# Weight sums of a seven-product scheme by accumulating transfers, in a diffusion trunk of two layers

### Which function is being tuned?

```
def fc_mixer(h, w_in, conv_w, w_out, rows, row_len):
    bsz, L, _ = h.shape
    proj = h @ w_in
    u_a, z_a, b_b, c_b, v_b, z_b = jnp.split(proj, 6, axis=-1)
    ...
    return jnp.concatenate([y_a, y_b], axis=-1) @ w_out
```

### Which lines change?

T1, T2 and T3 are made by transfers. Each of the three slots is first loaded with a quarter (T1 and T3's with B12, T2's with B22; six loads a pair where there were four, counting B11, B21 and B22's own), and then a transfer issued by GpSimd adds a second operand to what the slot holds: B11 from device memory to T1, B22 from device memory to T3, and the finished T1, from SBUF, to T2. T4 stays on VectorE, which no longer forms T3. As a transfer adds only, signs move from the weights to the token sums and to three of the combinations. Waits follow from that; the order of VectorE's other work is kept.

```diff
         def weights_pool(pool, n):
 
-            quarter_wait(pool, n, 0)
-            if n == 2:
-                pool.wait_ge(lo_ready, 3)
-            else:
-                pool.wait_ge(lo_ready, pair_base(n - 1) + T1 + 1)
-            pool.tensor_tensor(qraw[T1], qraw[T3], qraw[B11], ALU.subtract).then_inc(w_sums, 1)
-            quarter_wait(pool, n, 1)
-            pool.wait_ge(w_sums, 2 * n - 3)
-            if n > 2:
-                pool.wait_ge(v_sums, 2 * n - 5)
-            pool.tensor_tensor(qraw[T2], b22_raw[n % 2], qraw[T1], ALU.subtract).then_inc(w_sums, 1)
-        def weights_t4_dve(dve, n):
-
-            dve.wait_ge(w_sums, 2 * n - 2)
+            pool.wait_ge(t_landed, 48 * (n - 1))
+            for slot, kt0, col, summed in ((T1, 0, PAIR_COLS[n][0], t1_summed), (T3, 4, PAIR_COLS[n][1], t3_summed)):
+                pool.dma_start(qraw[slot].rearrange("p (k n) -> p k n", n=P), fc_src[:, kt0:kt0 + 4, col:col + P],
+                               accum_op=ALU.add).then_inc(summed, 16)
+            pool.wait_ge(t1_summed, 16 * (n - 1))
+            pool.dma_start(qraw[T2], qraw[T1], accum_op=ALU.add).then_inc(t2_summed, 16)
+
+        def weights_dve(dve, n):
+
+            dve.wait_ge(t2_summed, 16 * (n - 1))
+            quarter_wait(dve, n, 1)
             if n > 2:
                 dve.wait_ge(lo_ready, pair_base(n - 1) + T4 + 1)
-            dve.tensor_tensor(qraw[T4], qraw[T2], qraw[B21], ALU.subtract).then_inc(v_sums, 1)
-
-        def weights_t3_dve(dve, n):
-            dve.tensor_tensor(qraw[T3], b22_raw[n % 2], qraw[T3], ALU.subtract).then_inc(v_sums, 1)
+            dve.tensor_tensor(qraw[T4], qraw[T2], qraw[B21], ALU.add).then_inc(v_sums, 1)
...
             if n < 23:
-                weights_t4_dve(dve, n + 1)
+                weights_dve(dve, n + 1)
             dve.wait_ge(unit_used, base + T3 + 1)
...
             if n < 23:
-                weights_t3_dve(dve, n + 1)
                 part_lo(dve, n + 1, T2)
...
+        def quarter_load(sp, dst, kt0, col, landed_sem):
+
+            sp.dma_start(dst.rearrange("p (k n) -> p k n", n=P), fc_src[:, kt0:kt0 + 4, col:col + P]).then_inc(landed_sem, 16)
+
+        def slot_wait(sp, n, r):
+
+            sp.wait_ge(lo_ready, pair_base(n - 1) + r + 1 if n > 2 else r // 2 + 1)
+
         def quarter_loads(sp, n):
...
+            left, right = PAIR_COLS[n]
+            slot_wait(sp, n, B11)
+            quarter_load(sp, qraw[B11], 0, left, half_landed[0])
+            slot_wait(sp, n, B21)
+            if n > 2:
+                sp.wait_ge(v_sums, n - 2)
+            quarter_load(sp, qraw[B21], 4, left, half_landed[1])
+            sp.wait_ge(lo_ready, pair_base(n - 2) + B22 + 1 if n > 3 else 4)
+            quarter_load(sp, b22_raw[n % 2], 4, right, half_landed[1])
+            slot_wait(sp, n, T2)
+            quarter_load(sp, qraw[T2], 4, right, t_landed)
+            slot_wait(sp, n, T3)
+            quarter_load(sp, qraw[T3], 0, right, t_landed)
+            slot_wait(sp, n, T1)
+            if n > 2:
+                sp.wait_ge(t2_summed, 16 * (n - 2))
+            quarter_load(sp, qraw[T1], 0, right, t_landed)
```

More of the change, by code:

```diff
@@ L273, in build_step @@
         half_landed = [sem(f"half_landed{k}") for k in range(2)]
-        w_sums, v_sums = sem("w_sums"), sem("v_sums")
+        t1_summed, t2_summed, t3_summed, t_landed, v_sums = (
+            sem("t1_summed"), sem("t2_summed"), sem("t3_summed"), sem("t_landed"), sem("v_sums"))
         s_done, s_hi = sem("s_done"), sem("s_hi")
@@ L892, in quarter_wait @@
         def quarter_wait(eng, n, q):
-            eng.wait_ge(half_landed[q % 2], 32 * (n - 1))
+            eng.wait_ge(half_landed[q % 2], (16, 32)[q % 2] * (n - 1))
         def part_hi(act, n, r):
@@ L903, in part_hi @@
                 quarter_wait(act, n, {B11: 0, B21: 1, B22: 3}[r])
+            elif r in (T1, T2, T3):
+                act.wait_ge({T1: t1_summed, T2: t2_summed, T3: t3_summed}[r], 16 * (n - 1))
             else:
-                act.wait_ge(w_sums if r in (T1, T2) else v_sums, 2 * (n - 2) + {T1: 1, T2: 2, T4: 1, T3: 2}[r])
+                act.wait_ge(v_sums, n - 1)
             act.activation(qhi[r], b22_raw[n % 2] if r == B22 else qraw[r], ACT.Copy).then_inc(hi_ready, 3 if (n, r) == (23, B22) else 1)
@@ L1115, in fourier_first_dve @@
             dve.wait_ge(v_done, 2 * KT)
-            dve.tensor_tensor(S1raw, xT0[:, 0:4, H1], xT0[:, 4:8, H1], ALU.add).then_inc(s_done, 1)
+            dve.tensor_tensor(S1raw, xT0[:, 0:4, H1], xT0[:, 4:8, H1], ALU.subtract).then_inc(s_done, 1)
             dve.wait_ge(act_freed, 1)
@@ L1124, in fourier_first_dve @@
             dve.wait_ge(s_done, 3)
-            dve.tensor_tensor(S4raw, xT0[:, 4:8, H0], S2raw, ALU.subtract).then_inc(s_done, 1)
+            dve.tensor_tensor(S4raw, xT0[:, 4:8, H0], S2raw, ALU.add).then_inc(s_done, 1)
             dve.wait_ge(s_done, 4)
             s_lo_dve(dve, 0)
-            weights_t4_dve(dve, 2)
-            weights_t3_dve(dve, 2)
+            weights_dve(dve, 2)
             s_lo_dve(dve, 1)
@@ L1215, in pair_dve @@
             dve.wait_ge(combined, sums(n, U3))
-            dve.tensor_tensor(dst[:, 1, H1], PS[:, BANK[T1], 0:HALF], u3, ALU.add).then_inc(combined, 1)
-            dve.tensor_tensor(u2, PS[:, BANK[T1], 0:HALF], u2, ALU.add).then_inc(combined, 1)
+            dve.tensor_tensor(dst[:, 1, H1], PS[:, BANK[T1], 0:HALF], u3, ALU.subtract).then_inc(combined, 1)
+            dve.tensor_tensor(u2, PS[:, BANK[T1], 0:HALF], u2, ALU.subtract).then_inc(combined, 1)
             if n < 23:
@@ L1224, in pair_dve @@
             dve.wait_ge(unit_used, base + T4 + 1)
-            dve.tensor_tensor(dst[:, 0, H1], u3, PS[:, BANK[T4], 0:HALF], ALU.subtract).then_inc(combined, 1)
+            dve.tensor_tensor(dst[:, 0, H1], u3, PS[:, BANK[T4], 0:HALF], ALU.add).then_inc(combined, 1)
             if k == "u":
@@ L2144, in _ @@
                 quarter_loads(sp, n)
-            sp.wait_ge(w_sums, 2 * len(PAIRS))
-            sp.wait_ge(v_sums, 2 * len(PAIRS))
+            sp.wait_ge(v_sums, len(PAIRS))
             for v in range(8):
```

### What did one profiled run look like?

The page is one execution under the profiler, slowest core; times in us unless marked ns, Lnnn a source line. Parts: engine busy times, 40 slices in busy tenths (PEclk is TensorE's granted clock), DMA queues, the critical chain, the costliest instruction groups (busy, mean ns, idle before and its releaser), DMA issues.

```text
span 1177.7 us, 19458 instructions
## 1 busy us (share of the span) xinstructions
PE 1087.3 (92%) x6931; PEld 1006.6 (85%) x6931; DVE 917.2 (78%) x1577; ACT 563.0 (48%) x1154; POOL 350.2 (30%) x451
## 2 busy tenths in 40 slices
PE   5898999988898899999899999999999999879997
PEld 3797989888888888788899999999999999867785
DVE  2689999999999989747869696969696978766444
ACT  5343333333333334335565666666656666565321
POOL 1322221233333221013033443443443444443001
PEclk9899999999999999999999999999999999989999
DMA  9624334333333376314234343434343424272702
GB/s 325 210 82 116 101 107 117 102 95 98 97 99 95 104 280 199 100 37 161 75 91 140 92 131 107 130 108 130 108 126 96 126 85 136 79 263 86 293 19 90
DMA packets 178854, 148.24 MB, mean 126 GB/s; under 512 B 7964, under 2 KB 157828, under 8 KB 178388
## 3 DMA queue, kind: packets, MB, share of 16 engines
q1 hardware_dynamic: 173476, 130.08, 35.7%
q0 software_dynamic: 4864, 16.83, 4.9%
q10 hardware_dynamic: 432, 0.21, 0.1%
HBM read 134.32 MB, written 12.78 MB: 125 GB/s over the span
## 4 chain that ended last, share of the span: by engine, by line
PE 30%; DVE 18%; ACT 9%; issue 5%; DMA 3%; POOL 1%; SPq 1%; DVEq 0%; ACTq 0%; POOLq 0%
PE PS L526 13%; PE PS L1730 9%; DVE big L1940 4%; DVE big L1917 3%; ACT big L1851 2%; ACT big L1863 2%; PE PS L1789 2%; DVE big L1282 2%; DVE w_lo L301 2%; ACT w_hi L295 1%; DMA big<-l_scr 1%; DMA big<-y_scr 1%; PE PS L1491 1%; DVE big L1964 1%; PE PS L1716 1%
## 5 line engine op out<-in xcount | busy, mean ns | idle before, releaser
L906 ACT ACTIVATE w_hi<-raw_w 128x512 fp32r<-128x512 f32 x154 | 89.6, 624 | 168.3 <-DVE raw_w L935 56.0
L856 PE MATMUL PS<-h_hi,w_hi 128*128 128x320 f32 x352 | 113.9, 324 | 26.5 <-DVE big L1217 12.6
L301 DVE TENSOR_TENSOR w_lo<-raw_w,w_hi 128x1024 fp32r<-128x1024 f32 x84 | 110.6, 1321 | 28.3 <-ACT w_hi L295 27.1
L911 DVE TENSOR_TENSOR w_lo<-raw_w,w_hi 128x512 fp32r<-128x512 f32 x154 | 121.2, 813 | 6.8 <-ACT w_hi L906 6.7
L1716 PE MATMUL PS<-h_hi,w_hi 128*128 128x320 f32 x480 | 118.3, 328 | 0.0
L856 PE MATMUL PS<-h_hi,w_lo 128*128 128x320 f32 x352 | 111.2, 316 | 0.0
L856 PE MATMUL PS<-h_lo,w_hi 128*128 128x320 f32 x352 | 111.0, 315 | 0.0
L1716 PE MATMUL PS<-h_hi,w_lo 128*128 128x320 f32 x480 | 109.4, 309 | 0.0
L1716 PE MATMUL PS<-h_lo,w_hi 128*128 128x320 f32 x480 | 109.3, 309 | 0.0
L295 ACT ACTIVATE w_hi<-raw_w 128x1024 fp32r<-128x1024 f32 x84 | 88.0, 1050 | 39.9 <-PE PS L526 33.5
L856 PEld LDWEIGHTS PS<-h_hi,w_hi 128*128 128x128 f32 x352 | 68.1, 193 | 34.0 <-DVE big L1217 15.9
(11 more groups left out here) (276 smaller groups left out, 3013.3 us busy)
## 6 DMA issues: line engine op xcount, KB each, us to landing
raw_w<-in_ssd_w_in_dram SPq DMA_DIRECT2D x48, 512.0 KB, 5.0
raw_w<-in_fc_w_in_dram SPq DMA_DIRECT2D x88, 256.0 KB, 3.0
big<-l_scr SPq DMA_DIRECT2D x40, 512.0 KB, 4.5
big<-in_w_mod_dram POOLq DMA_DIRECT2D x32, 512.0 KB, 3.9
big<-in_w_mod_dram SPq DMA_DIRECT2D x16, 512.0 KB, 8.2
raw_w<-in_fc_w_out_dram SPq DMA_DIRECT2D x16, 512.0 KB, 4.4
raw_w<-in_ssd_w_out_dram SPq DMA_DIRECT2D x16, 512.0 KB, 7.8
y_scr<-big SPq DMA_DIRECT2D x40, 128.0 KB, 1.8
```

The source lines that it names most:

```text
L301: dve.tensor_tensor(w_lo[:, slot, :], raw_w[:, slot, :], w_hi[:, slot, :].bitcast(F32), ALU.subtract).then_inc(lo_ready, 1)
L856: mm = pe.matmul(PS[:, BANK[r], 0:HALF], w[:, ws], h, start=(kt == 0 and j == 0), stop=(kt == 3 and j == 2))
L906: act.activation(qhi[r], b22_raw[n % 2] if r == B22 else qraw[r], ACT.Copy).then_inc(hi_ready, 3 if (n, r) == (23, B22) else 1)
L911: dve.tensor_tensor(qlo[r], b22_raw[n % 2] if r == B22 else qraw[r], qhi[r].bitcast(F32), ALU.subtract).then_inc(lo_ready, 3 if (n, r) == ...
```

### How fast was the old version?

| What | Value |
|---|---|
| Median of 3 runs | 1180.3 us (1178.32 to 1180.64) |
| The profiled execution's own time | 1179.51 us |
| Its span | 1177.7 us |
| TensorE matmuls busy | 1087.3 us (92%) |
| VectorE busy | 917.2 us (78%) |
| GpSimd busy | 350.2 us (30%) |
| ScalarE busy | 563.0 us (48%) |
| GpSimd's T1 sum (L921), 22 of them | 38.4 us, mean 1745 ns |
| VectorE's low parts of the pairs (L911), 154 of them | 121.2 us, mean 813 ns |
| Loads of quarters, 88 of them | 256 KB each, 3.0 us to landing (median) |

### What was expected?

The prediction took the loop through T1's slot as the bound: 3.1 + 4.5 + 4.5 + 5.5 is 17.6 us, about 18 with waits, against 16. Over 22 pairs, 45 to 55 us more: 1230 us, range 1172 to 1300.

### Did it help?

Change in run time: +7.1%.

| | Before | After |
|---|---|---|
| Median | 1179.42 us (4 runs) | 1263.65 us (1261.65 to 1266.41, 4 runs) |
| Span of the profiled execution | 1177.7 us | 1262.2 us |
| VectorE busy | 917.2 us | 868.5 us |
| TensorE matmuls busy | 1087.3 us | 1111.2 us |
| Granted TensorE clock, mean | 0.984 | 0.954 |

The ratio is 1.0715, with a 95% interval of 1.0691 to 1.074: slower by 84 us. The bytes read from device memory rose from 134.32 to 157.38 MB.

What follows compares the result with a forecast made beforehand.

Steps and rivals of the forecast that it cites:

- this round: Pair stage, once around each pair through T1's slot: 17.6 us, about 18 with waits, against 16 us a pair before.
- VectorE, T4 sum to T1's low part: Pair stage, VectorE's in-order work from the T4 sum through T1's next low part: about 5.5 us without the T3 sum.
- Load of T1: Pair stage, refill of T1's slot once its low part is done: a 256 KB load lands 3.1 us after issue.
- Transfer into T1: Pair stage, accumulating transfer into T1 after its load: estimated at 4.5 us with issue and waits.
- Transfer into T2: Pair stage, accumulating transfer from T1 into T2, ahead of the T4 sum: estimated at 4.5 us with issue and waits.
- A gain of 0.67 us for the T3 sum: Pair stage, VectorE: one sum removed, taken to be as long as the 0.67 us of the one that stays.
- 1 to 2 us from GpSimd's subtractions: Pair stage, VectorE: another 1 to 2 us a pair won back once both GpSimd subtractions are removed.
- about 12 us a pair: Pair stage: VectorE's work after the change was put at about 12 us a pair.
- about 12 us for the 84 matmuls: Pair stage: TensorE's own 84 matmuls of a pair were put at about 12 us.
- the round with transfers of 3 us: Pair stage: with accumulating transfers landing in under 3 us, the loop through T1 would fall to about 14 us.
- The way to the other side: Pair stage: accumulating transfers land in under 3 us, freed VectorE time shows, 1150 us; chance of faster 0.2.
- The strongest rival: Pair stage, raised with the experiments: nine transfers a pair are the limit; a second T1 slot stays within some 20 us of 1263.

### Why was the prediction right, and where its sizes were off?

**The main cause.** The changed kernel is slower by 84 us because T1's slot has one copy, and everything that refills it now lies in one closed round: T1's low part frees the slot, a load fills it, one transfer adds B11, a second adds T1 to T2, and only then can VectorE, which works in order, form T4 and go on to the next low part of T1. With a second slot for T1, and all nine transfers a pair kept, the kernel took 1162.29 us; with that slot taken back, and with it the early load and transfer of T1 that it allows, 1265.40 us. VectorE's idle time ahead of the T4 sums was 127.6 us in the changed kernel and 10.2 us with two slots.

**The direction and the reason were right.** 1230 us had been predicted, with 1172 to 1300 us as the range and slower as the likeliest case, on the ground that this round is longer than a pair had been. A pair took 16.05 us before, from T4 sum to T4 sum, where 16 us had been estimated, and 19.94 us after.

**The round was sized too short.** It had been put at 17.6 us and about 18 with waits; measured, it was 20.44 us in one pair, followed in the profile's chain from T4 sum to T4 sum, and a pair took 19.94 us on average. This is why 84 us came where about 50 had been said. Two terms were too small, the transfer into T1 by 1.8 us and the load by 1.1; the 4.5 us for a transfer that adds had been an estimate from plain transfers. Term by term:

| Link of the round | Predicted, us | Measured after, us |
|---|---|---|
| VectorE, T4 sum to T1's low part | 5.5 | 5.64 in this pair |
| Load of T1 | 3.1 | 4.20 in this pair, 3.7 median of the stage's loads |
| Transfer into T1 | 4.5 with issue and waits | 5.99 and 0.29 ahead of it; 5.5 median with T3's |
| Transfer into T2 | 4.5 with issue and waits | 4.01 and 0.28 ahead of it; 3.4 median |

The load was taken from the trace of before, with four loads a pair; with nine transfers a pair the loads took 3.7 us at the median. The transfer into T1 was sized by plain transfers of 512 KB issued by GpSimd (4.0 us); adding from device memory took more for half the bytes, and T3's beside it did not explain that: issued after T2's, it left T1's at 4.68 to 5.77 us in four pairs.

**What VectorE was to win, it won, and it did not count.** A gain of 0.67 us for the T3 sum and 1 to 2 us from GpSimd's subtractions had been expected a pair. VectorE's busy time fell by 48.7 us (917.2 to 868.5), 2.2 us a pair: its low parts went from a mean of 813 to 682 ns over 154 of them (20.3 us), the modulation rows from 1444 to 1277 ns over 64 (10.8 us), and 22 sums of some 0.7 us went (estimate: 15 us). That GpSimd's sums had held VectorE up is read from the trace of before, where a low part took 1.78 us beside a 2.10 us subtraction and 0.64 us without one. The Trainium skill, in "SBUF — State Buffer" (section "Who interferes with whom"), says that a VectorE instruction with two inputs in SBUF contends with a GpSimd instruction that reads SBUF; the trace agrees, by the 1.78 against 0.64 us and in that the mean lengths fell once the subtractions were gone. All of this turned into waiting for T2: busy time left an engine that then stood idle inside the round.

Three figures beside the round do not come out as stated, and the 1230 us did not rest on them. VectorE had been put at about 12 us a pair, but 357.36 of 380 us is 15.0 of 16 us, and less the expected gains 12.4 to 13.4; measured, it was 12.85 (269.83 us in 21 pairs). TensorE had been put at about 12 us for the 84 matmuls; in the trace of before it was busy 14.8 us a pair, with other matmuls among them. And the round with transfers of 3 us adds up to 14.6 us, not about 14.

**The way to the other side was named too narrowly.** It had been said that the kernel would be faster, 1150 us, if accumulating transfers landed in under 3 us. They did not (medians of 3.4 us from T1 into T2 and 5.5 us from device memory). But with the second slot the same kind of transfers gave 1162.29 us, 1.4% below before, with loads that took longer (4.2 us). Not the speed of the transfers was missing but a slot that lets them go ahead.

**The strongest rival fell.** If the traffic of nine transfers had been the limit, the second slot could not have helped. That slot raised the rate in the pair stage from 150 to 198 GB/s and the DMA engines' busy share from 0.67 to 0.87. In a smaller way transfers do lengthen each other: with T1 added on GpSimd instead, the transfers into T2 took 5.6 us (median) with T3's issued just ahead of them and 3.9 with T3's behind, and the kernel 1247.36 and 1214.57 us, with the same bytes moved. Nor was it a slower TensorE: its granted clock in the pair stage was lower (0.89 against 0.98), but over the last 13 pairs the chain that ended last holds nothing of TensorE.

### What carries over to other kernels?

Before work moves from an engine to transfers, follow the buffer it fills around one whole period: last read, refill, each transfer that waits for the one before, first use, next last read. If that round is longer than the period, the engine time that was freed becomes waiting, even with bandwidth to spare. A second buffer at the one slot where the round closes can then be worth more than a faster link: here it gave 103 us for 256 KB at a time, and T1's transfer replaced by an addition on GpSimd 49 us at best. And a link cut out of a round is worth its length only if the transfer it ran beside does not move to the next link.

### What did the runs show of the hardware?

- An accumulating transfer of 256 KB from device memory in 512-byte pieces took 4.4 to 6.6 us from issue to landing in the changed kernel; one of the same bytes within SBUF, in whole rows, took 3.3 to 4.0 us. The instruction that issues it shows 1.27 us or more on GpSimd for the first and 0.87 us for the second.
- Two such transfers side by side are not free: the one within SBUF went from 3.4 us (median) to 5.6 when another was issued just ahead of it, and took 3.9 with that other one behind it.
- A VectorE subtraction can stand for microseconds beside a GpSimd sum, all operands of both in SBUF. In the kernel with two slots a low part, 0.68 us otherwise, took 4.44 us beside two sums of GpSimd (start, length, engine, line):

```profile
250.50 4.44 DVE L924 TENSOR_TENSOR w_lo<-raw_w,w_hi 128x512 fp32r<-128x512 f32 x1
...
250.80 3.59 POOL L1345 TENSOR_TENSOR big<-big 128x640 f32<-128x640 f32 x2
```

- The granted TensorE clock in the pair stage fell from a mean of 0.98 (75 to 410 us) to 0.89 (75 to 500 us) in the changed kernel, and was 0.98 with two slots (75 to 400 us). In one pair TensorE stood still for 3.81 us ahead of 239.09 us; from 239.1 to 244.6 us the granted clock was 0.50 (1.2 of 2.4 GHz), from 250 to 253 us 1.00 again. With the same 2054 matmuls in the records, TensorE's busy time in the stage was 337.96 us at 0.89 and 308.49 us at 0.98. The low clock came with the waiting and went with it.
